# Reordering the output products of two token tiles ahead of a gather of experts

**Profiler page.** One profiled execution on the slowest core, in us unless ns is written; L12 is line 12 of the kernel. 1 busy time (PEld: TensorE's weight loads), 2 busy tenths in 40 slices (PEclk: granted clock), 3 DMA queues, 4 the chain that ended last, 5 costly groups with the idle time before them and its releaser, 6 DMA issues.

```text
span 1109.5 us, 11288 instructions
## 1 busy us (share of the span) xinstructions
PE 976.7 (88%) x3307; PEld 527.5 (48%) x3307; DVE 658.1 (59%) x1547; ACT 326.1 (29%) x816; POOL 523.6 (47%) x578
## 2 busy tenths in 40 slices
PE   3999999999998788777869989879798998699998
PEld 3858655864543233222325534334353443355654
DVE  5957776985764864765675675567445554332142
ACT  4113232222221211111053634412254440144161
POOL 1210011667777777777656645656564573100000
PEclk9999999999999789998889999999899999899999
DMA  9998855999999999999999999999999998894760
GB/s 340 322 386 324 312 196 175 376 380 404 409 409 411 412 413 411 412 414 410 398 412 409 411 406 406 402 410 398 411 410 406 408 390 329 315 342 136 276 228 19
DMA packets 142040, 394.90 MB, mean 356 GB/s; under 512 B 16744, under 2 KB 23456, under 8 KB 141856
## 3 DMA queue, kind: packets, MB, share of 16 engines
q0 software_dynamic: 75392, 274.86, 62.9%
q1 hardware_dynamic: 64224, 118.61, 29.5%
q10 hardware_dynamic: 2368, 0.76, 0.3%
HBM read 393.15 MB, written 1.05 MB: 355 GB/s over the span
## 4 chain that ended last, share of the span: by engine, by line
PE 52%; DMA 30%; POOL 6%; issue 5%; DVE 4%; ACT 2%; SPq 0%; DVEq 0%; POOLq 0%; ACTq 0%
DMA wring<-in_peer_u,ids 18%; PE bank L1777 17%; PE bank L1825 12%; PE bank L1508 8%; DMA wring<-in_peer_v,ids 4%; POOL wring L998 4%; DMA wring<-in_ada_w 3%; PE bank L1585 3%; PE bank L1846 2%; DMA R<-in_w_in 2%; DMA R<-in_peer_u,ids 2%; PE bank L1498 1%; DMA last_row<-in_peer_v,ids 1%; DVE wring L2389 1%; POOL R L998 1%
## 5 line engine op out<-in xcount | busy, mean ns | idle before, releaser
L2389 DVE CUSTOM_DVE_ANT_0 wring<-wring,bank 128x1024 f32<-128x1024 f32 x224 | 273.2, 1220 | 223.6 <-DMA wring<-in_peer_u,ids 220.5
L998 POOL DMA_INDIRECT wring<-in_peer_v,ids x224 | 211.8, 946 | 154.8 <-PE bank L1777 78.2
L1777 PE MATMUL bank<-wring,R 128*128 128x512 f32 x496 | 241.7, 632 | 42.6 <-ACT R L1266 34.7
L998 POOL DMA_INDIRECT wring<-in_peer_u,ids x224 | 215.3, 961 | 76.0 <-issue 57.9
L1777 PE MATMUL bank<-wring,modb 128*128 128x512 f32 x384 | 182.6, 615 | 26.1 <-DMA wring<-in_peer_v,ids 15.2
L1777 PEld LDWEIGHTS bank<-wring,R 128*128 128x128 f32 x496 | 95.8, 200 | 168.6 <-issue 142.6
L1777 PEld LDWEIGHTS bank<-wring,modb 128*128 128x128 f32 x384 | 70.9, 194 | 117.2 <-issue 85.3
L1051 POOL TENSOR_SCALAR small<-small 128x1 f32<-128x1 f32 (+3 forms) x13 | 2.5, 193 | 212.5 <-ACTq L1347 118.7
L1825 PE MATMUL bank<-R,hT 128*128 128x512 f32 (+1 forms) x192 | 90.4, 597 | 5.5 <-DMA R<-in_w_in 5.5
L1825 PE MATMUL bank<-wring,hT 128*128 128x512 f32 (+1 forms) x192 | 83.6, 587 | 0.0
L1259 ACT ACTIVATE small<-small 128x8 f32<-128x8 f32 x32 | 6.7, 209 | 230.9 <-DVE small L2389 230.9
(11 more groups left out here) (387 smaller groups left out, 1247.4 us busy)
## 6 DMA issues: line engine op xcount, KB each, us to landing
wring<-in_w_in SPq DMA_DIRECT2D x14, 2048.0 KB, 14.5
wring<-in_ada_w SPq DMA_DIRECT2D x8, 2048.0 KB, 14.1
R<-in_w_in SPq DMA_DIRECT2D x8, 2048.0 KB, 19.7
wring<-in_w_out SPq DMA_DIRECT2D x6, 2048.0 KB, 10.7
wring<-in_ada_w SPq DMA_DIRECT2D x8, 1024.0 KB, 15.3
R<-in_w_out SPq DMA_DIRECT2D x4, 2048.0 KB, 19.8
wring<-in_peer_wq SPq DMA_DIRECT2D x2, 2048.0 KB, 10.4
wring<-in_peer_u,ids POOLq DMA_INDIRECT x224, 13.2
```

The costliest lines, as they stand in the source:

```text
L998: pool.indirect_dma_start(dst, None, table, bass.IndirectOffsetOnAxis(index, 0)).then_inc(landed, 16)
L1777: last = pe.matmul(pb[half][:, :], diag[b][:, s, :], v_place(n, b, s)[:, half * 512:(half + 1) * 512], start=False, stop=last_row, skip_gr ...
L2389: dve.tensor_tensor_reduce(row, row, h_psum(t), 1.0, 0.0, ALU.mult, ALU.add, a8[:, b, s:s + 1]).then_inc(u_free, 1)
```

**Old kernel.**

- time, median of 3 runs: 1110.46 us (1109.51 to 1113.84)
- the profiled execution's own time: 1111.61 us
- its span in the profile: 1109.5 us
- busy: TensorE, VectorE, ScalarE, GpSimd: 88%, 59%, 29%, 47%
- HBM read: 393.15 MB, 355 GB/s over the span
- the chain that ended last, by engine: TensorE 52%, DMA 30%, GpSimd 6%

**Reference program.**

```python
y = jnp.concatenate([rmsnorm(merge(o_na), out_norm_na_g[l]),
                     rmsnorm(merge(o_dil), out_norm_dil_g[l])], axis=-1) @ w_out[l]
x = x + g1 * y
h2 = rmsnorm(x, norm2_g[l]) * (1.0 + sc2) + sh2
x = x + g2 * peer(h2, peer_wq[l], peer_subkeys[l], peer_u[l], peer_v[l])
...
def peer(h, wq, subkeys, u_tab, v_tab):
    q = (hf @ wq).reshape(T, PEER_HEADS, 2, PEER_DKEY // 2)
    sc = jnp.einsum('thpd,pnd->thpn', q, subkeys, preferred_element_type=jnp.float32)
    top_v, top_i = lax.top_k(sc, PEER_TOPK)
    ...
    best_v, best_j = lax.top_k(cand_v, PEER_TOPK)
    ids = jnp.take_along_axis(cand_id, best_j, axis=-1)
    gates = jax.nn.softmax(best_v, axis=-1)
    ...
        ub = jnp.take(u_tab, ib, axis=0)
        a = jnp.einsum('td,ted->te', xb, ub, preferred_element_type=jnp.float32)
        w = gb * jax.nn.gelu(a, approximate=False)
        vb = jnp.take(v_tab, ib, axis=0)
        return jnp.einsum('te,ted->td', w.astype(vb.dtype), vb)
```

**Change tried.** The job lists are reordered. Tile 0's output products, both parts, now come before any of tile 1's; tile 1's part 0 follows them, and its part 1 moves into the router's list behind head 0's scores. The transposes of tile 0's rows move ahead of the last modulation sums and of the subkeys' transposes. VectorE interleaves the last modulation sums with tile 0's gated adds, and makes tile 1's gated adds and modulation around its choice of head 0's experts. GpSimd takes tile 1's inverse root after the fifth gather. ScalarE's copies and squares follow the same order. In VectorE's first piece the wait for scores `("sc", 0, 1)` moves from its first step to its fourth, and the steps of choosing that it delays are made two at a time there.

```diff
--- before.py
+++ after.py
@@ -172,24 +172,22 @@
         if h == 12:
             out.append(("oT", 0))
         if h >= NH:
-            out.append(("half", 0, h - NH, 0))
-    return out + [("half", 1, t, 0) for t in range(NT)]
+            out.append(("half", h - NH, 0, 0))
+    return out
 
 
 def y_schedule():
 
 
-    out = [("ada", 10), ("oT", 1)]
-    for t in range(NT):
-        out += [("half", ch, t, 1) for ch in range(2)]
-        if t == 0:
-            out += [("skT", 0), ("ada", 11)]
-    return out
+    out = [("ada", 10), ("oT", 1)] + [("half", ch, 0, 1) for ch in range(2)] + [("half", ch, 1, 0) for ch in range(2)]
+    return out + [("hT", 0), ("ada", 11), ("skT", 0)]
 
 
 def router_schedule():
 
-    return [("q0", 0, 0), ("q0", 0, 1), ("s0", 0), ("q0", 1, 0), ("q0", 1, 1), ("hT", 1), ("s0", 1), ("first", 1), ("pq", 1, 0), ("pq", 1, 1), ("sc", 0, 1), ("pq", 2, 0)]
+    out = [("q0", 0, 0), ("q0", 0, 1), ("s0", 0), ("half", 0, 1, 1), ("half", 1, 1, 1)]
+    out += [("q0", 1, 0), ("q0", 1, 1), ("s0", 1), ("hT", 1), ("first", 1), ("pq", 1, 0), ("pq", 1, 1)]
+    return out + [("sc", 0, 1), ("pq", 2, 0)]
 
 
 def late_router():
@@ -412,10 +410,15 @@
                 b.plan(("oT", t, job[1]), 6 + t)
         elif job[0] == "skT":
             b.plan(("skT",))
-    b.next, b.width = 0, 4
-    for g in range(2):
-        b.plan(("hT", 0, g))
+        elif job[0] == "half" and job[3] == 0:
+            b.plan(("y", job[1], job[2]), 4 + job[1])
+        elif job[0] == "hT":
+            b.next, b.width = 0, 4
+            for g in range(2):
+                b.plan(("hT", 0, g))
     for job in router_schedule():
+        if job[0] == "half":
+            continue
         if job[0] == "hT":
             for g in range(2):
                 b.plan(("hT", 1, g), 6 + g)
@@ -1060,8 +1063,7 @@
                 inverse_rms(g + 1, (ss[:, 2 * g:2 * g + 2], rstd[:, 2 * g:2 * g + 2], 512))
             pool.wait_ge(gain_folded, 1)
             load_gains(pool, 0, first_gains2_landed)
-            for t in range(NT):
-                inverse_rms(3 + t, (ss[:, t:t + 1], rstd[:, t:t + 1], D))
+            inverse_rms(3, (ss[:, 0:1], rstd[:, 0:1], D))
 
             pool.wait_ge(first_head_ready, 1)
 
@@ -1069,6 +1071,8 @@
                 if s % (GROUP // 2) == 0:
                     await_full(pool, ("y", s // (GROUP // 2), 1))
                 u_rows(0, s, first=True)
+                if s == GROUP // 2:
+                    inverse_rms(4, (ss[:, 1:2], rstd[:, 1:2], D))
             for k in range(PIECES):
                 piece(k)
 
@@ -1196,8 +1200,8 @@
                 act.wait_ge(heads_ready, g + 1)
                 squares([hrow[:, t, g * 512:(g + 1) * 512] for t in range(NT)], [2 * g, 2 * g + 1])
 
-            def evac_oT(g):
-                for t in range(NT):
+            def evac_oT(g, tiles=range(NT)):
+                for t in tiles:
                     pb = await_full(act, ("oT", t, g))
                     columns = backwards(quad(pb[:, :])) if g == 0 else quad(pb[:, :])
                     free(act.activation(hT[:, 4 * g:4 * g + 4, t * P:(t + 1) * P], columns, ACT.Copy), ("oT", t, g))
@@ -1232,8 +1236,9 @@
                 elif kind == "oT":
                     evac_oT(0)
             norm_heads(1)
+            evac_oT(1, [0])
             ada_out(10)
-            evac_oT(1)
+            evac_oT(1, [1])
             def rows_to_psum(t):
 
                 act.wait_ge(rows_ready, 3 * NT + t + 1)
@@ -1241,12 +1246,13 @@
                     pb = claim(act, ("h", t, half))
                     full(act.activation(pb[:, :], hrow[:, t, half * 512:(half + 1) * 512], ACT.Copy), ("h", t, half))
 
-            for t in range(NT):
+            def norm_rows(t):
                 act.wait_ge(x_ready, t + 1)
                 squares([xrow[:, t, :]], [t])
-                if t == 0:
-                    ada_out(11)
-                    evac_T("hT", None, [0])
+
+            norm_rows(0)
+            evac_T("hT", None, [0])
+            ada_out(11)
 
             def exponentials_of_gates(k):
                 act.wait_ge(softmax_shift, k + 1)
@@ -1288,6 +1294,9 @@
             for job in router_schedule():
                 if job[0] == "hT":
                     evac_T("hT", None, [1])
+                elif job[0] == "half":
+                    if job[1] == 1:
+                        norm_rows(1)
                 elif job[0] == "q0":
                     if job[2] == 1:
                         h = job[1]
@@ -1685,8 +1694,10 @@
                     transpose_heads(1)
                 elif job[0] == "skT":
                     transpose_subkeys()
+                elif job[0] == "hT":
+                    transpose_tile("hT", 0, 3 * NT)
                 else:
-                    output_half(job[1], job[2], 1)
+                    output_half(job[1], job[2], job[3])
 
             def head_queries(h, i):
 
@@ -1752,10 +1763,11 @@
                 else:
                     queries(job)
 
-            transpose_tile("hT", 0, 3 * NT)
             for job in router_schedule():
                 if job[0] == "q0":
                     head_queries(job[1], job[2])
+                elif job[0] == "half":
+                    output_half(job[1], job[2], job[3])
                 elif job[0] == "s0":
                     head_scores(job[1])
                 elif job[0] == "first":
@@ -2227,7 +2239,6 @@
                 drained(dve, ("ada", i))
             fold_gain(4, 1)
             dve.sem_inc(gain_folded, 1)
-            sum_ada(11)
 
             def modulated(t):
 
@@ -2236,13 +2247,14 @@
                 chain.link(dve.scalar_tensor_tensor(hrow[:, t, :], xrow[:, t, :], rstd[:, t:t + 1], modb[:, 4, :], ALU.mult, ALU.mult))
                 dve.tensor_tensor(hrow[:, t, :], hrow[:, t, :], modb[:, 3, :], ALU.add).then_inc(rows_ready, 1)
 
-            for t in range(NT):
-                for ch in range(2):
-                    add_gated(("y", ch, t), 2, ch, t, x_ready if ch == 1 else None)
-                if t == 0:
-                    pb = await_full(dve, ("skT",))
-                    free(dve.tensor_copy(skT[:, :, :].rearrange("p a b -> p (a b)"), pb[:, 0:2 * P]), ("skT",))
-                modulated(t)
+            sum_ada(11, range(0, 4))
+            add_gated(("y", 0, 0), 2, 0, 0)
+            sum_ada(11, range(4, 6))
+            add_gated(("y", 1, 0), 2, 1, 0, x_ready)
+            sum_ada(11, range(6, KD))
+            modulated(0)
+            pb = await_full(dve, ("skT",))
+            free(dve.tensor_copy(skT[:, :, :].rearrange("p a b -> p (a b)"), pb[:, 0:2 * P]), ("skT",))
 
 
             def steps_done():
@@ -2352,6 +2364,8 @@
                 v0, v1 = top_v[:, 0, 0, :], top_v[:, 0, 1, :]
                 for part in (3, 4, 5):
                     choose(0, part, 0, 1)
+                chain.wait()
+                add_gated(("y", 1, 1), 2, 1, 1, x_ready)
                 chain.step(dve.match_replace(sums, best_v[:, 0, 0:GROUP], sums, -3.0e38))
                 chain.wait()
                 chain.step(dve.tensor_copy(corner[:, 0:GROUP, 0:GROUP], sums.rearrange("p (a b) -> p a b", a=GROUP)))
@@ -2365,7 +2379,9 @@
                     choose(0, part, 0, 1, GROUP, TOPK)
 
             first_eight()
+            add_gated(("y", 0, 1), 2, 0, 1)
             other_eight()
+            modulated(1)
             dve.memset(zeros, 0.0).then_inc(zeros_set, 1)
             await_full(dve, ("ada", 11))
             chain.wait()
@@ -2419,9 +2435,12 @@
                             weights(n - 1, (b + 1) % 2)
                         if next_piece:
                             i = b * GROUP + s - (GROUP if first else 0)
-                            if first and i == 0:
+                            if first and i == 3:
                                 drained(dve, ("sc", 0, 1))
-                            if 0 <= i < 16:
+                            if first and 3 <= i < 6:
+                                choose(k + 1, 2 * i - 6)
+                                choose(k + 1, 2 * i - 5)
+                            elif (6 if first else 0) <= i < 16:
                                 choose(k + 1, i)
                             if i == (15 if first else 16):
                                 choose(k + 1, 16)
```

**Predicted.** The prediction took two parallel paths as the bound: the one to the first gather and TensorE's router products. Some nine gathers gain 6.3 us, the rest lose about 5; without a written sum it gave 1115.5 us, range 1107 to 1119.

**Effect.** The kernel now needs 0.82% more time.

The changed kernel takes 1121.1 us (median of 4 runs, 1118.96 to 1121.33) against 1110.6 us before (here the median of 4 runs as well); the ratio is 1.0082, 95% interval 1.0066 to 1.0098. So it is slower, by 7 to 11 us or about 0.8%. The forecast was 1115.5 us, with a range up to 1119. The profiled execution took 1120.97 us; its span, from the first to the last instruction, is 1119.1 us.

A forecast was written before the change was run, and what follows sets the result against it.

The forecast's parts named there:

- The first gather goes 6.3 us sooner: Path to the first gather: with tile 0's output products first, it goes at about 190.2 instead of 196.47 us.
- Only some nine gathers win by it, since the V gathers wait for tile 1's products by code: Gathers: only some nine start earlier; the rest, held by tile 1's products, start about 5 us later.
- Tile 1's rows at 200.4 instead of 191.1 us: Tile 1's normalised rows: they wait for both output products, gated add, candidate choice (3.9 us) and modulation (2.5 us).
- Its first queries 5.5 us later, and the rest with them: TensorE: tile 1's queries start near 202.4 instead of 196.91 us, and the expert products also 5.5 us later than 228.75.
- The transfers have no spare rate to catch up: Transfers behind the later gathers: no spare rate to make up their start about 5 us later.
- The rival: Queued transfers absorb TensorE's delay and early gathers count in full: 6.3 us faster, about 1104 us; chance of faster 0.13.

**Why the forecast had the direction right and the size wrong.**

The main cause is that the normalised rows of the second token tile (tile 1) come late. With the change they are done at 202.09 instead of 191.13 us, TensorE waits 4.29 us for them, its next products run at the lower clock (1.2 GHz) for a while, and its run of router and expert products reaches the first expert group at 238.75 instead of 228.75 us; the end moves with it (span 1119.1 instead of 1109.5 us). That this alone is enough was shown on the kernel before: with only this tile's modulation moved behind the choice of the other eight experts, no product moved and the first gather where it was, it took 1120.75 us, as the changed kernel's 1121.1. In all kernels that were run the end moves with the first expert product and not with the first gather:

| kernel | first gather, us | tile 1's first queries start, us | first expert products start, us | mean DMA rate up to 300 us, GB/s | span, us | time, us |
|---|---|---|---|---|---|---|
| before | 196.47 | 196.91 | 228.75 | 328 | 1109.5 | 1110.6 |
| changed | 191.19 | 204.96 | 238.75 | 314 | 1119.1 | 1121.1 |
| changed, tile 1's second products put back ahead of the queries | 200.44 | 200.91 | 232.75 | 322 | 1113.8 | 1115.75 |
| changed, first gather held behind the inverse root | 197.10 | 203.11 | 237.41 | 316 | 1117.7 | 1119.37 |
| changed, idle stretch filled with useless products | 191.03 | 204.01 | 235.85 | 318 | 1116.5 | 1117.33 |
| changed, tile 1's rows modulated sooner | 190.64 | 201.71 | 236.45 | 317 | 1117.5 | 1118.19 |
| before, only tile 1's modulation late | 196.07 | 206.48 | 238.97 | 314 | 1118.9 | 1120.75 |

The later start of the expert products (4.0 to 10.2 us) comes back in the span within 0.9 us each time. The traces also show why it cannot be made up. From 300 to 900 us the DMA engines are busy throughout (share 1.03) at 408 or 409 GB/s, in all seven kernels; so what has not been moved by 300 us is moved later at no higher rate. In the changed kernel that is 14 GB/s less over 300 us, 4.2 MB or 10.3 us at this rate, against 9.6 us in the span; for the five others the same sum gives 4.4, 8.8, 7.3, 8.1 and 10.3 us against 4.3, 8.2, 7.0, 8.0 and 9.4.

The direction was a lean: the forecast was 5 us slower, in a range that reached from 3 us faster to 8.5 us slower. Its steps:

- *The first gather goes 6.3 us sooner*: right. It went 5.28 us sooner, in an execution that was already 1.54 us late when it came to the changed part (16 earlier matmuls had run at the lower clock): 6.8 us.
- *Only some nine gathers win by it, since the V gathers wait for tile 1's products by code*: right, and shown. Nine U gathers went early; then GpSimd stood idle for 9.62 us, and the first V gather went 7.2 us later than before. With the first gather held back by 5.9 us in the changed kernel, the time was 1119.37 us, not above the 1121.1.
- *Tile 1's rows at 200.4 instead of 191.1 us*: right. 202.09, less the 1.54 us, is 200.55. Two small misses cancel: tile 1's second output products ended at 193.08 us (191.5 less the 1.54, forecast 192.3), and VectorE then waited 0.4 us longer than it needed to for tile 1's inverse root, which GpSimd makes only behind five gathers and which the sum did not have.
- *Its first queries 5.5 us later, and the rest with them*: this step failed. It had the order's price right and put the price of the idle stretch at nothing: TensorE's work was priced at the durations of a kernel in which it waits for no more than 0.9 us at a time there. The queries' start slipped by 8.05 us: 1.54 from the earlier lateness, 0.89 from slower transposes (1.93 instead of 1.04 us), and 5.62 from the order, which is the 5.5 of the forecast. The queries themselves took another 1.95 us. So the lower clock behind the idle stretch (0.53 and 0.62 of full) costs 0.89 + 1.95 = 2.84 us, and 5.62 + 2.84 = 8.46 us is what the profile gives to the change, within the measured 7 to 11. With the stretch filled by useless products the clock stayed at 1.00, the queries took 7.38 us, and the kernel 1117.33 us.
- *The transfers have no spare rate to catch up*: right, by the rates above; the 10.0 us were 9.6 at the end.
- The rival, 6.3 us faster if queued transfers absorb TensorE's delay, did not come about in any run; the quickest of the six other kernels took 1115.75 us.

The Trainium skill's page "TensorE: Matmul & The Clock Gate", part 1 on the clock gate, says that 1.2 GHz is TensorE's default, to which it falls back when idle, and that activity releases the full clock; the traces agree, with a granted clock of 0.53 behind 4.29 us of idleness and 1.00 again from 210 us. The same part says that the number of slow matmuls differs from run to run. The loss does here: behind the wait of 1.55 us for the scaled heads, ahead of tile 0's second output products, the next 32 matmuls of output products took 14.00 us in the changed kernel's trace and 15.70 in those of two kernels that differ from it only behind this place.

What stays open: whether the 1.5 us at 82 us were in the other runs of the changed kernel too. That the DMA rate hands the delay on from 300 us to the end fits seven traces, and no run tested it by itself. And with tile 1's second products put back, 4.0 us of delay remained; its parts (about 1.6 us of clock, 0.8 us of a later copy of queries, and most of the rest from transposes behind head 1's scores, whose results ScalarE copies last) were read from the trace and not tested one by one.

**What to carry to other kernels.**

Before one path is brought forward, follow what is pushed back to where it is next needed: here the second tile's rows had 3.8 us of slack (done at 191.13, TensorE at their transposes at 194.91 us) and were made 9.4 us later by the order alone. An early start of transfers gains only as far as the next transfer that waits for something else, so look for that wait first. And where a change opens an idle stretch on TensorE, price the work behind it at the lower clock as well: here 2.8 us on top of 5.6. A delay ahead of a long stretch in which the DMA engines are already busy throughout, here from 300 to 900 us, was not made up in any of these kernels.

**What was not expected of the hardware.**

- The clock fell behind shorter idle stretches than the one that this change made. After 2.36 us of idleness, 1.09 us of transposes and 0.94 us of idleness, 64 matmuls that take 7.38 us at full clock took 10.28; after a wait of 1.55 us the clock fell in some traces (0.66 in 164 to 168 us in one) and not in others (1.00).
- Useless products kept it up: with 3.60 us of them in a stretch of 4.45 us the granted clock stayed at 1.00 behind it.
